# Rotary pairs over two tiles, rotated rows moved by two DMA queues, and squares of the differential heads summed on VectorE

### Which function is being tuned?

```python
def rope(x, positions):              # x: (B, S, 4 heads, 2, 64)
    ...
    x1, x2 = xf[..., : d // 2], xf[..., d // 2:]
    return jnp.concatenate([x1 * cos - x2 * sin, x2 * cos + x1 * sin], axis=-1)

def rms_norm(x, g):
    return x * lax.rsqrt(jnp.mean(jnp.square(x), axis=-1, keepdims=True) + LN_EPS) * g

def diff_attention(q, k, v, lam_vecs, lambda_init, subln_g):
    ...
    p = jax.nn.softmax(jnp.where(allowed, s, NEG_INF), axis=-1)
    a = p[:, 0] - lam * p[:, 1]
    o = jnp.einsum('bhqk,bkhe->bqhe', a, v)     # 4 heads of 128
    return rms_norm(o, subln_g) * (1.0 - lambda_init)

def hybrid_mixer(...):
    qa, ka, va, qb, kb, vb = split(x @ w_in)
    qa, ka = rope(qa), rope(ka)
    ya = diff_attention(qa, ka, va, ...)
    yb = chunk_rel_attention(qb, kb, vb, rel_bias)
    return concatenate([ya, yb]) @ w_o
```

### What does the change do?

The weight columns of the rotary heads are laid out anew on the host: a pair of tiles (c, c+1) holds the first halves of the rotary pairs in tile c and the second halves in tile c+1, for two heads. VectorE makes four products per pair of tiles, GpSimd a difference and a sum into eight staging tiles, and DMAs of 32 partitions move their rows to their places in QKT: the first head's by SyncE's queue, the second's by ScalarE's. The permutation matmul and ScalarE's cast are gone, and ScalarE issues the copies of the sine table, SyncE those of the cosine table. The sum of squares is taken head by head on VectorE within the combination, and the order of the norm's units behind a pair is another one.

```diff
-ROPE = [(4 * half + c, G) for p in range(2) for half in range(2) for G in (2 * p, 2 * p + 1) for c in range(4)]
+ROPE = [(4 * half + c, G) for p in range(2) for half in range(2) for G in (2 * p, 2 * p + 1) for c in (0, 2)]
...
 # projection_order
             out.append(("qk", c, G))
-            turned.append((c, G))
-            if len(turned) > 1:
-                out.append(("rot",) + turned.pop(0))
+            if c % 2:
+                out.append(("rot", c - 1, G))
...
-    return o + [("vb", 0)] + [("rot",) + u for u in turned] + [("vb", 1), ("vb", 2)]
+    return o + [("vb", 0), ("vb", 1), ("vb", 2)]
...
 # attention_order
-                apart = (1, 2, 2, 3, 4, 6, 7) if g != DIFF_SEQ[-1] else (1, 3, 4, 6, 9, 11, 12)
-                for n, unit in zip(apart, (("sq", long), ("sq", g), ("rs", long, g), ("nm", long), ("nm", g), ("dt", long),
-                                           ("dt", g))):
-                    later.setdefault(m + n, []).append(unit)
+                apart = (2, 2, 3, 4, 5, 7) if g != DIFF_SEQ[-1] else (3, 3, 4, 5, 8, 11)
+                for n, unit in zip(apart, (("rs", long), ("nm", long), ("rs", g), ("nm", g), ("dt", long), ("dt", g))):
+                    later.setdefault(m + n - 1, []).append(unit)
...
 # SyncE
-            e.wait_ge(s_sin, 3)
+            e.wait_ge(s_sin, 1)
...
                     e.dma_start(out=cos_t[out, cs], in_=ang_c[rows, :]).then_inc(s_cos_t[g], 16)
-                    e.dma_start(out=sin_t[out, cs], in_=(ang_s if r % 2 else ang_p)[rows, :]).then_inc(s_sin_t[g], 16)
-            e.wait_ge(s_rope, 32)
+            for n, (c, G) in enumerate(ROPE):
+                for s in range(2):
+                    u = 2 * n + s
+                    e.wait_ge(s_rope, u + 1)
+                    for i in range(2):
+                        r = 64 * i + 32 * s
+                        e.dma_start(out=QKT[r:r + 32, c, G * 512:(G + 1) * 512],
+                                    in_=turned[u % 8][32 * i:32 * i + 32, :]).then_inc(s_turned[u % 8], 16)
...
 # GpSimd
                 elif k == "rot":
-                    emptied(e, ("qk", c, G), it)
-                    e.tensor_tensor(QKT[:, c, G * 512:(G + 1) * 512], scr[2 * (n % 2)], scr[2 * (n % 2) + 1],
-                                    ALU.add).then_inc(s_rope, 1)
+                    e.wait_ge(s_prod, 2 * n + 2)
+                    if n >= 4:
+                        e.wait_ge(s_turned[2 * n % 8], 64 * (n // 4))
+                    e.tensor_tensor(turned[2 * n % 8], scr[0], scr[1], ALU.subtract).then_inc(s_rope, 1)
+                    emptied(e, ("qk", c, G), ("qk", c + 1, G))
+                    if n >= 4:
+                        e.wait_ge(s_turned[(2 * n + 1) % 8], 64 * (n // 4))
+                    e.tensor_tensor(turned[(2 * n + 1) % 8], scr[2], scr[3], ALU.add).then_inc(s_rope, 1)
...
-                elif k == "sq":
...
-                        e.tensor_tensor(ysq[:, 512 * q:512 * q + 512], yf, yf, ALU.mult).then_inc(s_ysq, 1)
...
 # TensorE
-                elif k == "rot":
-                    n = ROPE.index(it[1:])
-                    b = claim(it)
-                    e.wait_ge(s_q16, n + 1)
-                    done(e.matmul(PS[b], perm, q16[n % 8], start=True, stop=True), it)
...
                     if m == 0:
-                        e.wait_ge(s_rope, 32)
+                        for i in range(8):
+                            e.wait_ge(s_turned[i], 256)
...
 # ScalarE
+            def second_head(n):
+                c, G = ROPE[n]
+                for s in range(2):
+                    u = 2 * n + s
+                    e.wait_ge(s_rope, u + 1)
+                    for i in range(2):
+                        r = 64 * i + 32 * s
+                        e.dma_start(out=QKT[r:r + 32, c + 1, G * 512:(G + 1) * 512],
+                                    in_=turned[u % 8][64 + 32 * i:96 + 32 * i, :]).then_inc(s_turned[u % 8], 16)
...
-                    e.activation(ang_p, ang_s, AF.Sin, scale=-1.0).then_inc(s_sin, 1)
                     e.activation(ang_s, ang_s, AF.Sin).then_inc(s_sin, 1)
+                    e.wait_ge(s_sin, 2)
+                    for g in range(NG):
+                        for r in range(4):
+                            e.dma_start(out=sin_t[32 * r:32 * r + 32, g * 512:(g + 1) * 512],
+                                        in_=ang_s[32 * g:32 * g + 32, :]).then_inc(s_sin_t[g], 16)
...
-                elif k == "qk" and it[1] < 8:
+                elif k == "rot":
                     n = ROPE.index(it[1:])
-                    b = ready(e, it)
-                    if n >= 8:
-                        ready(e, ("rot",) + ROPE[n - 8])
-                    e.copy(q16[n % 8], PS[b]).then_inc(s_q16, 1)
+                    if n >= 1:
+                        second_head(n - 1)
+                elif it == ("vb", 0):
+                    second_head(len(ROPE) - 1)
...
 # VectorE, diff_combine
                 i.then_inc(s_yb, 1)
+                e.wait_ge(s_yb, combined["do", g, h])
+                if summed[0]:
+                    e.wait_ge(s_ss, summed[0])
+                for q in range(2):
+                    i = e.scalar_tensor_tensor(ysq[q], y[:, q, h, :], 1.0, y[:, q, h, :], ALU.mult, ALU.mult,
+                                               accum_out=ssd[g % 2][:, 4 * q + h:4 * q + h + 1])
...
 # VectorE, "rot"
-                    empties(e.tensor_tensor(scr[2 * (n % 2)], PS[b], cos_t[:, cs], ALU.mult), ("qk", c, G))
-                    b = ready(e, it)
-                    empties(e.tensor_tensor(scr[2 * (n % 2) + 1], PS[b], sin_t[:, cs], ALU.mult), it)
+                    if n:
+                        e.wait_ge(s_rope, 2 * n - 1)
+                    e.tensor_tensor(scr[0], PS[a], cos_t[:, cs], ALU.mult).then_inc(s_prod, 1)
+                    e.tensor_tensor(scr[1], PS[b], sin_t[:, cs], ALU.mult).then_inc(s_prod, 1)
+                    if n:
+                        e.wait_ge(s_rope, 2 * n)
+                    empties(e.tensor_tensor(scr[3], PS[a], sin_t[:, cs], ALU.mult), ("qk", c, G))
+                    empties(e.tensor_tensor(scr[2], PS[b], cos_t[:, cs], ALU.mult), ("qk", c + 1, G))
...
-                elif k == "sq":
...
-                        e.reduce_sum(ssd[g % 2][:, 4 * q:4 * q + 4], ysq[:, 512 * q:512 * q + 512].rearrange(
-                            "p (x e) -> p x e", x=4), mybir.AxisListType.X).then_inc(s_ss, 1)
...
 # host
+    halves = lambda w: w.reshape(D, 2, 4, 2, 32).transpose(0, 1, 3, 2, 4).reshape(D, 512)
+    columns = [wi[:, 1024:1536], halves(wi[:, 0:512]), halves(wi[:, 512:1024])]
```

More of the change, by code:

```diff
@@ L105, in projection_order @@
     o += [("ld", s, j) for s in ("w1", "x1") for j in range(4)] + [("ld", "w2", 0), ("xld", 2), ("xld", 3)]
-    o += [("va", t) for t in range(4)] + [("qk", c, 0) for c in range(4)] + [("rot", c, 0) for c in range(4)]
+    o += [("va", t) for t in range(4)] + [("qk", c, 0) for c in range(4)] + [("rot", c, 0) for c in (0, 2)]
     o += [("lam", 1)] + [("va", t) for t in range(4, 8)]
-    turned = []
     def heads(half, G, extra=()):
@@ L282, in psum_plan @@
             chunk_turn[0] += 1
-        elif k in ("va", "vb", "qk", "rot", "dt", "ct", "km", "vt", "kp", "vp", "wo", "tr", "S", "z", "vo",
+        elif k in ("va", "vb", "qk", "dt", "ct", "km", "vt", "kp", "vp", "wo", "tr", "S", "z", "vo",
                    "up", "dn"):
@@ L342, in build_program @@
     cf_d = din("cf32", [128, 8])
-    cb_d = din("cbf", [128, 256], BF16)
+    cb_d = din("cbf", [128, 128], BF16)
     out_d = nc.dram_tensor("out", [S_LEN, D], F32, kind="ExternalOutput").ap()
@@ L375, in build_program @@
         cf = f32(8)
-        cb = bf16(256)
+        cb = bf16(128)
         ones_bf = bf16(128)
@@ L391, in build_program @@
         ident = cb[:, 0:128]
-        perm = cb[:, 128:256]
         invf = cf[:, 0:1]
@@ L438, in build_program @@
         yb = [f32(1024).rearrange("p (q h e) -> p q h e", q=2, h=4) for _ in range(2)]
-        ysq = f32(1024)
+        top[0] += 4096
         y16 = [bf16(1024).rearrange("p (q h e) -> p q h e", q=2, h=4) for _ in range(2)]
@@ L462, in build_program @@
         at(m_sp + 4096)
-        q16 = [bf16(512) for _ in range(8)]
+        turned = [bf16(512) for _ in range(8)]
         at(m_sp + 12288)
         osum = f32(516).rearrange("p (t n) -> p t n", t=2)
+        ysq = [f32(128) for _ in range(2)]
         at(m_sp + 12288)
@@ L509, in build_program @@
         s_sin_t = [sem(f"sin_table{i}") for i in range(NG)]
-        s_q16 = sem("q16")
+        s_prod = sem("rope_products")
+        s_turned = [sem(f"rope_rows{i}") for i in range(8)]
         s_rope = sem("rope_done")
@@ L515, in build_program @@
         s_msk = sem("diff_masked")
-        s_ysq = sem("diff_squares")
         s_yb = sem("diff_heads")
@@ L632, in _ @@
         def _(e):
-            done_masks, done_squares, done_norms = [0], [0], [0]
+            done_masks, done_norms = [0], [0]
             order = [0]
@@ L682, in _ @@
```

(31 more changed lines are left out.)

### Where does the old version spend its time?

One profiled execution on the slowest core, in us unless ns is written; L12 is line 12 of the kernel. 1 busy time (PEld: TensorE's weight loads), 2 busy tenths in 40 slices (PEclk: granted clock), 3 DMA queues, 4 the chain that ended last, 5 costly groups with the idle time before them and its releaser, 6 DMA issues.

```text
span 1110.6 us, 19111 instructions; the slowest of 8 cores (1104.8 to 1110.6 us)
## 1 busy us (share of the span) xinstructions
PE 1030.1 (93%) x6704; PEld 519.9 (47%) x6704; DVE 559.3 (50%) x896; ACT 483.2 (44%) x613; POOL 270.5 (24%) x264
## 2 busy tenths in 40 slices
PE   4899999999988677899998999999999999999995
PEld 1344455655865344444444444444444444444442
DVE  3364345444566765567574464333333333335788
ACT  2233465665667688355376758200320031013344
POOL 3254203012131200046358766700000000000002
PEclk9999999999989677899999999999999999999998
DMA  9903402020856720300004202222140314020122
GB/s 147 212 20 66 87 1 39 1 40 1 134 96 134 178 71 2 114 1 1 1 1 76 39 14 64 36 41 47 30 76 1 50 28 76 1 38 1 76 114 114
DMA packets 16108, 63.07 MB, mean 57 GB/s; under 512 B 2320, under 2 KB 3600, under 8 KB 11920
## 3 DMA queue, kind: packets, MB, share of 16 engines
q0 software_dynamic: 7056, 38.28, 20.5%
q1 hardware_dynamic: 8960, 23.56, 6.1%
HBM read 89.62 MB, written 8.39 MB: 88 GB/s over the span
## 4 chain that ended last, share of the span: by engine, by line
PE 80%; DVE 7%; issue 5%; ACT 4%; DMA 2%; POOL 1%; DVEq 0%; ACTq 0%; POOLq 0%
PE psall L739 62%; PE psall L848 5%; PE psall L957 3%; PE psall L819 3%; PE psall L827 2%; PE psall L860 2%; PE psall L764 2%; DMA arena<-xt 2%; DVE psall L1280 1%; PE psall L925 1%; ACT arena L1040 1%; DVE arena L1190 1%; ACT arena L1070 1%; ACT arena L1045 1%; PE psall L745 1%
## 5 line engine op out<-in xcount | busy, mean ns | idle before, releaser
L739 PE MATMUL psall<-arena 128*128 128x512 bf16 (+1 forms) x3488 | 756.9, 375 | 8.6 <-DVE arena L1264 3.8
L739 PEld LDWEIGHTS psall<-arena 128*128 128x128 bf16 x3488 | 338.7, 98 | 393.7 <-issue 20.0
L1103 ACT ACTIVATE arena<-psall 128x1024 f32<-128x1024 f32 x64 | 65.2, 1024 | 306.3 <-PE psall L739 305.8
L1040 ACT ACTIVATE arena<-psall 128x1024 bf16<-128x1024 f32 (+1 forms) x144 | 132.7, 978 | 53.1 <-PE psall L819 52.8
L1359 DVE TENSOR_TENSOR arena<-arena,psall 128x1024 bf16<-128x1024 f32 x64 | 77.9, 1221 | 133.5 <-ACT arena L1103 133.5
L651 POOL TENSOR_TENSOR arena<-arena 128x1024 f32<-128x1024 f32 x32 | 75.4, 2356 | 92.8 <-ACT arena L1075 92.8
L645 POOL DMA_DIRECT2D arena<-wp x29 | 16.2, 559 | 308.9 <-PE psall L739 299.0
L1045 ACT ACTIVATE arena<-psall 128x1024 bf16<-128x1024 f32 (+1 forms) x72 | 70.3, 1001 | 22.6 <-DVE psall L1280 22.2
L848 PE MATMUL psall<-arena 128*128 128x129 bf16 x1088 | 77.9, 223 | 1.8 <-DVE arena L1190 1.5
L653 POOL TENSOR_TENSOR arena<-arena 128x1024 f32<-128x1024 f32 x32 | 75.3, 2353 | 4.6
L848 PEld LDWEIGHTS psall<-arena 128*128 128x128 bf16 x1088 | 65.2, 99 | 19.4 <-issue 15.0
(11 more groups left out here) (116 smaller groups left out, 810.8 us busy)
## 6 DMA issues: line engine op xcount, KB each, us to landing
arena<-wp POOLq DMA_DIRECT2D x30, 1024.0 KB, 9.7
arena<-x SPq DMA_DIRECT2D x4, 2048.0 KB, 10.0
out<-arena SPq DMA_DIRECT2D x15, 512.0 KB, 2.7
arena<-lnp SPq DMA_DIRECT2D x3, 1024.0 KB, 8.4
arena<-wp POOLq DMA_DIRECT2D x8, 256.0 KB, 17.7
arena<-xt POOLq DMA_DIRECT2D x8, 256.0 KB, 21.7
arena<-xt POOLq DMA_DIRECT2D x2, 1024.0 KB, 45.6
arena<-arena SPq DMA_DIRECT2D x32, 64.0 KB, 10.0
```

Source lines behind the costliest of these rows:

```text
L739: i = e.matmul(out, lhs, rhs, start=n == 0, stop=n == len(pairs) - 1)
L1040: empties(e.activation(p[:, :, 0:w], pspair(b)[:, :, 0:w], AF.Exp, scale=0.125), it)
L1103: e.activation(rl[n % 2].rearrange("p (t n) -> p t n", t=2), pspair(b), AF.Relu).then_inc(s_relu, 1)
```

### How fast was the old version?

| | before |
|---|---|
| median of 3 runs | 1111.06 us (1109.87 to 1111.87) |
| the profiled execution's own time | 1112.17 us |
| its span, slowest core (all cores 1104.8 to 1110.6) | 1110.6 us |
| PE, DVE, ACT, POOL busy | 93%, 50%, 44%, 24% |
| PE busy from 60 to 120 us, granted clock | 30.00 of each 30 us, 1.00 |
| mean of one rotary multiply, 128x512, on DVE | 0.69 us |
| mean of one rotary add (L674) on POOL, x32 | 1.266 us |
| the squares (L704) on POOL, x16, median | 1.036 us |
| their sums (L1293) on DVE, x16, median | 0.679 us |
| the second half of a head's combination (L1199) on DVE, 128x128, x64, median | 0.349 us |
| granted clock of PE from 360 to 390 us | 0.66 |

### What did the forecast say?

The prediction took TensorE as the bound in the projections, 100% busy from 60 to 120 us at full clock. Its terms -7 -2 +3 -3 summed to -9 us, giving 1102 us, range 1094 to 1109.

### Did it help?

The kernel needs nearly the same time, 0.26% more.

The changed kernel took 1113.76 us (median of 11 runs, 1112.31 to 1115.47), the kernel before 1111.07 us beside it. The ratio is 1.0026 with a 95% interval of 1.0018 to 1.0034: slower by 0.26%, where 9 us less was forecast. In some executions of a kernel the cores of one die run at a lower clock and take longer; all medians and ratios here leave those out.

What follows compares the result with a forecast made beforehand.

Steps and rivals of the forecast that it cites:

- removed matmuls: Projections: the 32 pair-swapping matmuls on TensorE go, 0.22 us each, 7 us gained on the path.
- early wait: Early projections: TensorE's 3.39 us wait for VectorE's first rotary products shrinks, counted as 2 us gained.
- the entry into attention: Last head tile's matmuls to first score: about 9 us instead of 6.0, as rotated rows land late; 3 us lost.
- the squares: Differential pair ends: VectorE's accumulated sums save 1.5 us at each of four, 6 in all; longer combinations leave net 3 gained.
- sentence on the other side: Rotated rows queue behind the weight load (+10 us), VectorE's longer combinations cost 5 us: 1117 us; chance of slower 0.07.

### Why was the prediction wrong?

The forecast was 1102 us, 9 us less, out of four terms: 7 us for removed matmuls, 2 us for an early wait, 3 us lost at the entry into attention, 3 us gained from the squares. The first held. The second came out in size, but mostly by another way. The third was too small, and the fourth had the wrong sign. In the mean span of the cores the kernel is 1.2 us longer, 10.2 us from the forecast: the first score was to come 6 us earlier and came 2.8 us earlier, the differential stage (first score matmul to last value matmul of differential attention) was to be 3 us shorter and was 5.5 us longer, and the stages behind it gave back 1.5 us that nobody had counted.

**The main cause of the measured outcome: the entry into attention, a term that was too small and half of it not named.** The projections ended 9.1 us earlier in the slowest core and 10.6 us earlier in the mean of the cores, and two waits for DMA took back 8.9 and 7.8 us of it. The prediction gave the last copies of rotated rows a landing of 4 us and called the entry 3 us worse, though the small copies that it compared them with had taken 6.1 us at the least. Beside the weight loads the copies landed in 9.3 us (median), where they needed 2.1 us on quiet DMA engines; and not one load ran beside them but two weight pieces and the 1 MB bias table, which SyncE issues right behind them. The other wait, 3.63 us for the weight piece of the value tiles, was not in the forecast at all: that piece was needed 9.3 us earlier, could be issued only 5.7 us earlier, and took 1.5 us longer to land. The proof is the run in which the changed kernel issued two other weight pieces and the bias tables only after the first scores: 1104.9 us instead of 1113.76, ratio to the kernel before 0.9944 instead of 1.0026, with the first score at 113.8 us instead of 120.5.

**The largest error of the forecast: the squares on VectorE, wrong sign.** The prediction counted 1.5 us gained at each of four pair ends, 6 in all, and 3 us lost in longer combinations. With the squares part alone (the sum of squares on VectorE and the new order of the norm's units, the rotary as before) the kernel took 1114.1 us against 1111.7, 0.21% slower, and the differential stage 3.6 us longer. Both halves of the term missed. TensorE's waits on ScalarE, which were to go, fell from 5.5 to 2.2 us, and 2.3 us of waits for GpSimd's normalising came up in their place, so about 1 us was gained and not 6. The waits on VectorE rose from 9.1 to 13.4 us. The prediction looked for them where short groups follow one another, and some of them were indeed waits for the copy that empties a head's banks; but VectorE also empties the banks of the projections that fill TensorE between the heads. At one such place TensorE waited 1.36 us with the squarings (two operations, two accumulator reads and a wait on the head's own result, 0.7 us together) and 0.66 us without. With 56 of the 64 squarings left out the kernel took 1105.66 us: the squarings cost 8.5 us of the differential stage (239.3 against 230.8 us), and what the part takes away or moves (GpSimd's squares, VectorE's sums, the order of the norm's units) is worth 4.9 us (235.7 against 230.8).

**The removed matmuls: held. The early wait: its size by luck in part.** The prediction took 7 us for 32 swapping matmuls and 2 us for an early wait of TensorE on VectorE, and the end of the projections moved by 9.1 us in the slowest cores. The 3.39 us wait near 40 us is gone. But four short waits for loads, 2.3 us in sum, stand where it stood, and up to the end of the projections TensorE was idle for 19.7 us instead of 20.0 (slowest cores; 18.6 instead of 20.2 in the mean). The rest of the 2 us came from the granted clock from 30 to 50 us, 1.00 instead of 0.91 (20 x 0.09 = 1.8 us, an estimate), which the prediction had not named.

**Together.** With the squares part put back, so only the rotary changed, and those loads later the kernel took 1101.61 us, ratio 0.9911. That this is the 9 us of the forecast is luck: it is what the projections gain, with about 2 us of waits left at the entry and no squares part, and the forecast had -3 for the squares and +3 for the entry. The prediction's sentence on the other side had named both costs, with 10 and 5 us, and the 1117 us that would come of it. Both could be read in the trace of the kernel before: table copies landing in 11.3 us beside loads, and TensorE waiting 3.8 us in the differential stage for casts of VectorE.

**What stays open.** With the rotary part alone and the loads later, the differential stage is still 1.5 us longer than before (237.2 us against 235.7). The traces say where: in the granted clock of the first 13 us of the stage.

| kernel | granted clock, first 13 us of the stage | differential stage |
|---|---|---|
| before | 1.00 in six cores | 235.1 to 235.5 us |
| before | 0.87 in two cores | 237.0 to 237.1 |
| rotary part, loads later | 0.87 in six cores | 236.9 to 237.1 |
| rotary part, loads later | 0.74 in two cores | 237.9 |
| squares part alone | 1.00 in four cores | 238.1 to 238.5 |
| squares part alone | 0.87 in four cores | 240.2 to 240.4 |

At the clock of 0.87 the rotary part with the loads later adds nothing to the stage, and at either clock the squares part adds 3.1 to 3.3 us. The rotary part leaves more cores at the lower clock. Why these and not others is not shown: with the loads late TensorE stood about 2 us before its first scores, but two cores of the kernel before had 0.87 without that wait. In the changed kernel the slowest core's granted clock is 0.50 from 123 to 126 us, the lower level of 1.2 GHz, after a stretch of 16 us in which TensorE was busy for 7.1. No run isolates the clock, and none shows which of the moved loads matters most.

### What carries over to other kernels?

Before moving data through DMA on the critical path, list which large loads are in flight at that moment, and which of them are themselves due: the copies and the loads delay each other, and the landing time to use is one from a stretch with the same traffic, not from a quiet one. Finishing a stage earlier also brings forward the moment when its successor's weights are needed; check whether their issue moves by as much.

An engine that is half idle is not free work space if it hands back buffers: ask what stands in its queue behind the added operations, and price them by the wait of the bound engine there. Judge two parts of one change separately; here one part was worth 2 us by itself and 9 us with the loads moved, the other cost 2.5 to 4 us, and together they made a small loss.

### What did the runs show of the hardware?

- A copy of 32 partitions by 1 KB between places of SBUF landed in 2.1 us (median) on quiet engines and in 9.3 us beside 1 MB loads of weights; the three loads around the entry took 8.5, 13.2 and 8.6 us without such copies beside them and 11.3, 14.7 and 12.4 us with them. The first number agrees with the fixed cost of about 2.0 us that the Trainium skill states in "DMA: Bandwidth & Descriptors", section "Anatomy of one DMA — SWDGE (gpsimd) path", though for loads that GpSimd issues.
- Issuing one such copy took SyncE 0.57 us and ScalarE 0.60 us (medians), so the four copies that each of the two queues has per pair of tiles hold it for about 2.4 us.
- A squaring with accumulation on 128x128 took 0.291 us and its accumulator read 0.081 us. Of the 64 squarings in the slowest core only two took longer than half a microsecond, 1.04 and 1.12 us, and both ran while GpSimd did its two multiplications (2.08 us in all). The Trainium skill, "SBUF — State Buffer", section "SBUF: two separate sides", states that a VectorE operation with two SBUF inputs and a GpSimd operation that reads SBUF exclude one another for a whole instruction; these two agree with that rule, since they ended at 192.43 and 193.49 us, about 0.15 us behind the ends of the two GpSimd multiplications (191.25 + 1.04 = 192.29, and 193.33).
- The granted clock behind the entry differed among cores of one run: 0.50 over the first 3 us and then 0.82 over the next 13 us in one core of the changed kernel, 0.74 and 0.93 in another, whose differential stage was 238.7 us against 242.1. Waits cost TensorE more than their length: behind waits of 3.6 to 4.1 us, at a granted clock of 0.50 to 0.58, 24 value matmuls took 6.66 to about 8.1 us, and 5.34 us in the cores that kept 1.00.
